# Two sums over expert rows: the last token tile on other engines, and what is asked for earlier

### What does this kernel compute?

```
for i in range(DEPTH):                                   # DEPTH = 2
    ...
    x = layer_norm(ALPHA * x + moe(x, router_w, router_b, exp_w_gate[i], exp_w_up[i], exp_w_down[i]),
                   ln_g[i, 1], ln_b[i, 1])
```

### Which lines change?

- The gathers of the first tile's rows (two per layer) are issued at the end of the expert stage, behind the wait for its last stores. The index tiles of the routing stage are kept and used, so the copies of the positions at the start of the sum stage go.
- The second layer's gain and shift vectors, broadcast to 128 rows, are loaded at the start of its expert stage's loop.
- The last tile no longer goes through TensorE: ScalarE multiplies x by ALPHA and the two gathered rows by their weights, and GpSimd adds them in SBUF.
- The other three tiles have two PSUM banks each. Each tile's transposes go to its own banks, the last tile's to the remaining two.
- ScalarE evaluates one Sqrt on a constant at the start of the stage.
- The order of column copies and roots on ScalarE and VectorE is new, and each layer has one more clearing of semaphores and one more barrier at its end.

```diff
-        g, b = (st.sb("g", [P, D]), st.sb("b", [P, D])) if second else (None, None)
+        rows = [[keep.row0[n]] + [st.sb(f"row{n}{t}", [P, D]) for t in range(1, NT)] for n in range(2)]
+        idx, (g, b) = keep.idx, keep.vecs or (None, None)
...
+        scaled, diag = st.sb("scaled", [P, P]), [st.sb(f"diag{n}", [P, LAST, P]) for n in range(2)]
         over = st.sb("over", [P, NT, P]) if second else None
-        s_ps = [[st.ps(f"s{r}{q}") for q in range(2)] for r in range(SUMS)]
+        s_ps = [[st.ps(f"s{t}{q}") for q in range(2)] for t in range(LAST)]
...
+        turned = s_ps + [t_ps]
+        vec_in, gb_in = st.sem("vec_in"), keep.vecs_in
...
+        got = [keep.got0] + [st.sem(f"got{t}") for t in range(1, NT)]
+        sum_ready, x_scaled, weighed, x_ready = st.sem("sum_ready"), st.sem("x_scaled"), st.sem("weighed"), st.sem("x_ready")
...
-                if second:
-                    sp.dma_start(g[:], bcast_rows(gain)).then_inc(gb_in, 16)
-                    sp.dma_start(b[:], bcast_rows(shift)).then_inc(gb_in, 16)
...
-                pool.wait_ge(idx_ready, 1)
-                for t in range(NT):
+                for t in range(1, NT):
                     for n in range(2):
                         pool.indirect_dma_start(out=rows[n][t][:], out_offset=None, in_=y,
                                                 in_offset=bass.IndirectOffsetOnAxis(ap=idx[n][:, t:t + 1], axis=0)) \
                             .then_inc(got[t], 16)
+                pool.wait_ge(x_scaled, 1)
+                for n in range(2):
+                    pool.wait_ge(weighed, n + 1)
+                    add = nc.gpsimd.tensor_tensor(x[:, LAST, :], x[:, LAST, :], rows[n][LAST][:], ALU.add)
+                    nc.gpsimd.drain()
+                add.then_inc(x_ready, 1)
...
             def _(pe):
                 def kept(t):
-                    if t >= SUMS:
-                        pe.wait_ge(sum_taken, t - SUMS + 1)
                     for q, cut in enumerate(halves):
-                        nc.tensor.matmul(s_ps[t % SUMS][q][:], keep[:], x[:, t, cut], start=True, stop=False)
+                        nc.tensor.matmul(s_ps[t][q][:], scaled[:], x[:, t, cut], start=True, stop=False)
...
                             pe.wait_ge(hat_ready, n + 1)
                         elif r == 0:
                             pe.wait_ge(over_ready, t + 1)
-                        if n >= 2:
-                            before = sum(on_dve(m) == on_dve(n - 2) for m in range(n - 1))
-                            pe.wait_ge(dve_done if on_dve(n - 2) else act_done, before)
...
-                            part, f = t_ps[r][:, c * P:(c + 1) * P], (4 * r + c) * P
+                            part, f = turned[t][r][:, c * P:(c + 1) * P], (4 * r + c) * P
                             if second is None:
...
                 n_c = len(vecs) * KD
-                pe.wait_ge(keep_ready, 1)
-                for t in range(SUMS):
+                pe.wait_ge(scaled_ready, 1)
+                for t in range(LAST):
                     kept(t)
                 pe.wait_ge(vec_in, 16 * len(vecs))
                 nc.tensor.transpose(t_ps[1][:, 0:n_c], crow[:], ident[0:n_c, 0:n_c]).then_inc(c_turned, 1)
                 pe.wait_ge(diag_ready, 1)
-                for t in range(SUMS):
-                    total(t)
+                total(0)
+                total(1)
                 if second is None:
                     turn(0)
-                kept(SUMS)
-                total(SUMS)
+                total(2)
                 for t in range(1 if second is None else 0, NT):
                     turn(t)
...
                 def spread(t):
-                    for q in range(2):
-                        dve.wait_ge(sum_ready, 2 * t + q + 1)
-                        V.bn_stats(stats[:, t, q, :], s_ps[t % SUMS][q][:])
+                    for q, cut in enumerate(halves):
+                        if t < LAST:
+                            dve.wait_ge(sum_ready, 2 * t + q + 1)
+                        else:
+                            dve.wait_ge(x_ready, 1)
+                        V.bn_stats(stats[:, t, q, :], s_ps[t][q][:] if t < LAST else x[:, t, cut])
...
                     for q, cut in enumerate(halves):
-                        V.scalar_tensor_tensor(x[:, t, cut], s_ps[t % SUMS][q][:], m, g[:, cut], ALU.subtract, ALU.mult)
-                    V.drain().then_inc(sum_taken, 1)
+                        V.scalar_tensor_tensor(x[:, t, cut], s_ps[t][q][:] if t < LAST else x[:, t, cut], m, g[:, cut],
+                                               ALU.subtract, ALU.mult)
+                    V.drain()
                     V.scalar_tensor_tensor(x[:, t, :], x[:, t, :], r, b[:], ALU.mult, ALU.add).then_inc(y_ready, 1)
...
-                V.tensor_copy(idx[0][:], posA[:])
-                V.tensor_copy(idx[1][:], posB[:])
-                V.drain().then_inc(idx_ready, 1)
-                V.tensor_scalar(keep[:], ident[:], ALPHA, None, ALU.mult).then_inc(keep_ready, 1)
-                V.memset(eps[:], EPS2)
-                for t in range(NT):
...
+                V.tensor_scalar(scaled[:], ident[:], ALPHA, None, ALU.mult).then_inc(scaled_ready, 1)
+                V.memset(eps[:], EPS2).then_inc(eps_ready, 1)
+                for t in range(LAST):
...
-                    if t == 2:
-                        columns(0)
-                columns(1)
-                columns(2)
+                    if second is None and t:
+                        columns(t - 1)
                 if second:
+                    columns(NT - 2)
                     again(NT - 1)
                 columns(NT - 1)
...
                 def hat(t):
                     act.wait_ge(rs_ready, t + 1)
                     for q, cut in enumerate(halves):
-                        nc.scalar.activation(x[:, t, cut], s_ps[t % SUMS][q][:], ACT.Identity, bias=nmr[:, t:t + 1],
-                                             scale=rstd[:, t:t + 1]).then_inc(hat_ready, 1)
-                    nc.scalar.drain().then_inc(sum_taken, 1)
+                        nc.scalar.activation(x[:, t, cut], s_ps[t][q][:] if t < LAST else x[:, t, cut], ACT.Identity,
+                                             bias=nmr[:, t:t + 1], scale=rstd[:, t:t + 1]).then_inc(hat_ready, 1)
...
+                def columns(t, r):
+                    n = 2 * t + r
+                    if on_dve(n):
+                        return
+                    act.wait_ge(t_ready, n + 1)
...
+                def weigh():
+                    act.wait_ge(got[LAST], 32)
+                    for n, w in enumerate((wA, wB)):
+                        nc.scalar.activation(rows[n][LAST][:], rows[n][LAST][:], ACT.Copy, scale=w[:, LAST:NT]).then_inc(weighed, 1)
+
+                nc.scalar.activation(x[:, LAST, :], x[:, LAST, :], ACT.Copy, scale=ALPHA).then_inc(x_scaled, 1)
+                act.wait_ge(eps_ready, 1)
+                nc.scalar.activation(warm[:], eps[:], ACT.Sqrt)
                 act.wait_ge(cols_ready, 1)
-                for t in range(NT):
-                    root(t)
-                    if second is None:
-                        hat(t)
-                        if t == 2:
-                            columns(0)
-                    else:
-                        if t:
-                            columns(t - 1)
-                        square(t)
-                for t in range(1 if second is None else NT - 1, NT):
-                    columns(t)
+                root(0)
+                if second is None:
+                    hat(0)
+                    root(1)
+                    hat(1)
+                    weigh()
+                    columns(0, 0)
+                    root(2)
+                    hat(2)
+                    columns(1, 0)
+                    root(3)
+                    hat(3)
+                    columns(2, 0)
+                    columns(3, 0)
+                else:
+                    square(0)
+                    root(1)
+                    weigh()
+                    columns(0, 0)
+                    square(1)
+                    root(2)
+                    columns(0, 1)
+                    columns(1, 0)
+                    square(2)
+                    root(3)
+                    columns(1, 1)
+                    columns(2, 0)
+                    square(3)
+                    columns(3, 0)
...
+                keep.load(sp)
...
+                pool.wait_ge(last_out, 16 * 12)
+                for n in range(2):
+                    pool.indirect_dma_start(out=keep.row0[n][:], out_offset=None, in_=y_dram,
+                                            in_offset=bass.IndirectOffsetOnAxis(ap=keep.idx[n][:, 0:1], axis=0)).then_inc(keep.got0, 16)
...
+class SumRows:
+
+    def __init__(self, nc, i, hold, norm):
+        sb = lambda n, shape, dt=F32: hold.enter_context(nc.sbuf_tensor(f"sum{i}_{n}", shape, dt))
```

(93 more changed lines are left out.)

### Where does the old version spend its time?

How to read it: one execution, slowest core, us unless ns; L and a number is a source line. 1 busy time by engine, 2 the same in 40 slices (tenths; PEclk the granted TensorE clock), 3 DMA queues, 4 the chain that set the end, 5 groups by cost and what they waited for, 6 DMA issues and landing times. The chain is left out here.

```text
span 3408.2 us, 40873 instructions
## 1 busy us (share of the span) xinstructions
PE 3050.8 (90%) x15195; PEld 1424.4 (42%) x15195; DVE 1764.9 (52%) x3808; ACT 633.8 (19%) x1348; POOL 348.5 (10%) x439
## 2 busy tenths in 40 slices
PE   7888799989987999799999999898699988898887
PEld 5445433334554333454444444665432332333232
DVE  6523488732343888339999910564333242424334
ACT  1134112122321111200100110453110100101011
POOL 0113111110222111010000000123100000000000
PEclk9989799989987999799999999999799999999998
DMA  7965399840042999343335245863399999999996
GB/s 263 251 216 218 133 396 394 349 132 31 13 173 96 349 400 404 133 160 120 110 121 149 97 162 175 300 215 152 158 384 428 429 428 429 428 429 429 428 428 291
DMA packets 188225, 886.19 MB, mean 260 GB/s; under 512 B 32120, under 2 KB 71936, under 8 KB 151760
## 3 DMA queue, kind: packets, MB, share of 16 engines
q1 hardware_dynamic: 156464, 794.98, 59.4%
q0 software_dynamic: 28288, 77.91, 6.5%
q10 hardware_dynamic: 3360, 11.80, 1.1%
HBM read 803.59 MB, written 80.99 MB: 260 GB/s over the span
## 5 line engine op out<-in xcount | busy, mean ns | idle before, releaser
L3384 PE MATMUL ec_gu<-ec_ring,ec_xg 128*64 128x512 f32 x2032 | 484.2, 622 | 92.7 <-DVE xT L3465 56.7
L245 PE MATMUL proj_ps<-xT,proj_w 128*128 128x512 f32 x992 | 430.7, 596 | 0.0
L245 PE MATMUL proj_ps<-proj_w,xT 128*128 128x512 f32 (+2 forms) x896 | 358.3, 562 | 6.6 <-DMA proj_w<-in_w_in 4.1
L3384 PEld LDWEIGHTS ec_gu<-ec_ring,ec_xg 128*64 128x64 f32 x2032 | 151.9, 143 | 412.6 <-issue 317.9
L245 PEld LDWEIGHTS proj_ps<-xT,proj_w 128*128 128x128 f32 x992 | 189.4, 191 | 237.5 <-issue 237.0
L245 PEld LDWEIGHTS proj_ps<-proj_w,xT 128*128 128x128 f32 x896 | 171.3, 192 | 191.6 <-issue 157.3
L1497 DVE STREAM_TRANSPOSE moe_xg<-moe_xs 32x256 f32<-32x256 f32 x360 | 229.1, 637 | 38.9 <-DMA moe_xs<-slots 33.5
L1436 PE MATMUL moe_gu_ps<-moe_w,moe_xg 128*64 128x512 f32 x1024 | 231.8, 606 | 10.7 <-DVEq L1486 4.8
L3404 PE MATMUL ec_yp<-ec_ring,ec_hT 128*64 128x512 f32 x1024 | 225.8, 597 | 9.5 <-issue 6.6
L274 ACT ACTIVATE proj_o<-proj_ps 128x512 f32<-128x512 f32 (+1 forms) x120 | 70.9, 590 | 611.6 <-PE proj_ps L245 611.6
L3545 ACT ACTIVATE xT<-ec_gu 64x512 f32<-64x512 f32 x64 | 37.8, 591 | 757.3 <-PE ec_gu L3384 756.1
(11 more groups left out here) (527 smaller groups left out, 3626.4 us busy)
## 6 DMA issues: line engine op xcount, KB each, us to landing
ec_ring<-in_w_up SPq DMA_DIRECT2D x64, 2048.0 KB
ec_ring<-in_w_down SPq DMA_DIRECT2D x64, 2048.0 KB
ec_ring<-in_w_gate SPq DMA_DIRECT2D x63, 2048.0 KB
moe_w<-in_exp_w_gate SPq DMA_DIRECT2D x32, 2048.0 KB, 13.0
moe_w<-in_exp_w_up SPq DMA_DIRECT2D x32, 2048.0 KB, 17.0
moe_w<-in_exp_w_down SPq DMA_DIRECT2D x32, 2048.0 KB, 19.9
proj_w<-in_w_in SPq DMA_DIRECT2D x22, 2048.0 KB, 10.9
proj_w<-in_w_ada SPq DMA_DIRECT2D x16, 1536.0 KB
```

The source lines that it names most:

```text
L245: mm = nc.tensor.matmul(bank[0:jb["op"], 0:jb["ow"]], lhs, rhs, start=(k == 0), stop=(k == nk - 1))
L3384: mm = nc.tensor.matmul(gu_ps[n][half, :], xg[:, k, c0:c0 + CAP], w[m][:, j * D_FF + n * 512:j * D_FF + (n + 1) * 512], start=(k == 0), st ...
```

### What were the times without the change?

| | us |
|---|---|
| time before, median of 3 runs | 3403.5 |
| the profiled execution's own time | 3409.9 |
| its span in the trace | 3408.2 |
| PE busy (90% of the span) | 3050.8 |
| DVE busy (52%) | 1764.9 |
| ACT busy (19%) | 633.8 |
| POOL busy (10%) | 348.5 |
| first sum stage: first VectorE work, ScalarE's and VectorE's last column copies end, next stage's first matmul | 689.8, 724.7 and 725.4, 726.4 |
| second sum stage: the same | 1385.2, 1435.6 and 1437.2, 1438.2 |
| last store of the expert rows issued, first and second layer | 686.8, 1382.2 |

### What was predicted before the run?

Both sum stages were taken as short engine-to-engine chains, ended by the last tile's way through. Sum: -15.5 + 2 x 2.6 + 0.5, about 10 us less; 3393.5 us predicted, 8 times in 10 between 3387 and 3400.

### Did it help?

Run time stayed within half a per cent, up by 0.42%.

The changed kernel takes 3419.4 us (median of 6 runs, 3415.3 to 3422.3), the kernel before beside it 3403.7: ratio 1.0042, 95% interval 1.0032 to 1.0052. It is 15.8 us slower; 10 us faster was forecast. The profiled execution after has a span of 3420.0 us, against 3408.2.

A forecast was written before the change was run, and what follows sets the result against it.

The forecast's parts named there:

- the price of the early gathers: End of each expert stage: GpSimd issues two gathers before the closing barrier, 1.0 us each and 0.3 between, about 2.4 us per layer.
- The stated counter-case: Gathers hold the barrier until they land, some 6 us more per layer; additions 2 to 3 us slower; about 3409 us; no chance stated.
- rows and vectors that are there at the start: Second sum stage: TensorE's 2.3 us wait for the first gathered rows goes, counted within the 11.5 us saved.
- 11.5 had been worked out: Second sum stage: last column copy ends about 40 us after the ALPHA identity is begun, where it was 51.6; 11.5 us less.
- 0.4 for the dropped index copies: Each layer: dropping the index copies saves 0.4 us, set against the gathers' issue of about 2.4 us.
- 4 and 0.4 were expected: First sum stage: 4 us less without table-load wait and fourth tile on TensorE; 0.4 us less for dropped index copies.
- The added barrier: One more barrier in each layer, costing perhaps 0.6 us.
- The 1 MB of vectors: Second expert stage: loading the vectors' 1 MB there costs up to 1 us.

### Why was the prediction wrong?

**The main cause.** Issuing the first tile's two gathers at the end of each expert stage put GpSimd's closing drain behind the last stores, in everybody's way. That drain takes 6.93 us for the 84 DMAs that GpSimd has issued in the stage, and in the kernel before it ran from 671.9 to 678.8 us, hidden under the last blocks' matmuls. With the gathers ahead of it in GpSimd's program it cannot begin before they are issued. All engines then wait at the stage's end for 10.4 us in the first layer and 10.3 in the second, and the time from the last store's issue to the first work of the sum stage grows from 3.0 and 2.9 us to 13.4 and 13.1. With the two gathers alone put back into the sum stage the kernel took 3399.8 us instead of 3419.4 (0.9983 of the kernel before beside it instead of 1.0042). With them alone moved early in the kernel before, it took 3425.8 instead of 3405.9.

**The step that failed** is the price of the early gathers. The forecast put it at GpSimd's issue alone, 2.4 us per layer, read from the gathers' rows; it was 10.4 us, 16 us more over the two layers. Issue, 2.3 us, was sized right. What was missed is what stands behind it: the drain. The profile's page shows no drains, since it counts no sequencer instructions as busy, but the instructions of the block's own line in the trace would have shown 6.93 us on GpSimd. The stated counter-case, that the barrier waits for the gathers' landing and the time is about 3409 us, had the right place and a part of the mechanism: issue and landing alone would have held 7.0 us, and the drain's own work on its 86 entries made it 10.4. That this work is a cost apart from the landing, three runs show. A kernel with semaphores alone at the stage's end started its sum stage 2.7 us after the last store, but then paused 7.7 us at GpSimd's next drain, between the two additions, and took 3411.7 us. One more drain placed where GpSimd idles took that to 3400.9 us. In the changed kernel, whose stage end keeps its drain, the same line gave 3413.3 us, with 7.0 us left at the stage's end, where landing is indeed what it waits for: the drain ends 0.1 us after it.

**Asking for both early was not needed.** The forecast counted rows and vectors that are there at the start among the second stage's savings. With the gathers put back the stages took 33.4 and 42.1 us, with early rows 33.9 and 41.9: once the vectors' loads are out of their way, the rows land while TensorE forms the kept part for 8 us. The wait was real, and either one of the two takes it away: with the rows alone early in the kernel before, the second sum stage went from 53.1 to 49.3 us, and with neither early in the changed kernel TensorE waited 1.1 us and the stage took 44.4. That last kernel still took 3399.5 us, no more than with the vectors early.

**The sum stages came out about as forecast.** From first VectorE work to the last column copy the second stage went from 52.0 to 40.1 us (11.9 less; 11.5 had been worked out, and 0.4 for the dropped index copies), the first from 35.6 to 32.5 (3.1 less, where 4 and 0.4 were expected). Of the kernel before there is one trace, and not all of the second stage's gain need be the new order: the mean granted clock of TensorE in that stage was 0.72 of 2.4 GHz before and 0.86 after, and with neither rows nor vectors early it was 0.77. What the clock gave of the 11.9 us was not isolated. The added barrier cost 0.4 and 0.8 us, near the 0.6 that was put in. The 1 MB of vectors, up to 1 us in the sum, was probably put too low: the second expert stage, from its first matmul on moe_gu_ps to the last store issued, took 280.1 to 281.8 us in the three traces without these loads and 282.6 to 283.7 in the five with them, about 2 us more.

**What stays open.** The four stretches around the sum stages give +6.6 us, the two spans differ by 11.8 and the medians by 15.8. Between the spans and the four stretches the rest is 0.2 us ahead of them, 1.0 between the two layers' stretches, where the vectors' loads have their part, and 3.9 behind the second sum stage, in stages that the change does not touch; that last stretch took 1969.9 to 1976.1 us in the traces of the eight kernels here, so 3.9 is within what varies. Between the spans and the medians, the profiled execution of the kernel before stood 6.2 us above its median, and that of the kernel after 2.5 above its own. For the same reason the kernel with the gathers put back gains 14.3 us in the traces' sum stages but only 6.0 in the medians: the gain read from the one trace of the kernel before may be too large, and how much of it lasts from run to run was not isolated. Nor is it shown why 86 entries kept the drain 0.8 us longer than the rate of the others gives.

### What carries over to other kernels?

Before putting work on GpSimd at the end of a stage, look at the drain of the block's own line: how long it takes, and under what it is hidden. A drain that runs unseen while its engine has nothing to do comes into everybody's way as soon as one late instruction stands ahead of it. Where GpSimd has issued many DMAs, a drain of its own at an idle place takes the cost out of sight. And a load is worth asking for early only if someone still waits for it when the rest of the change is in: here the rows were in time once the vectors' loads no longer stood ahead of them.

### What did the runs show of the hardware?

- GpSimd's drain after the expert stage's stores costs about 82.5 ns for each DMA that it issued since the last drain, even when all of them have landed: 6.93 us for 84 in the kernel before and in the four runs where it stands alone. With 92, 8 and 6 entries the pause between two additions was 7.69, 0.81 and 0.65 us. The rate is not the same everywhere: in the kernel before the drains that end the two projection stages took 2.84 us for 34 DMAs, 83.5 ns each, and 1.86 us for 54, only 34.5 ns each. What sets it was not tried.
- It also waits for what is still under way: with the earlier entries worked off, it ended 0.1 us after the last landing in both layers (696.22 after 696.10, 1395.55 after 1395.43).
- VectorE's 128x1024 operation with gain and shift took 2.97 us once in the changed kernel's second stage, where GpSimd's addition ran beside it (1423.77 to 1426.12), and 1.28 in the kernel before:

```profile
L1057 DVE SCALAR_TENSOR_TENSOR x<-x,exp_rstd,sum_b x4: 1283/1284/2973, 1419.3 to 1436.2; 128x1024 f32<-128x1024 f32 x4
```

The Trainium skill, "SBUF — State Buffer", section "SBUF: two separate sides", says that VectorE operations with two SBUF inputs and GpSimd operations that read SBUF lock each other out for the length of an instruction. The trace agrees: the operation began at 1424.23 and ended at 1427.20, 1.1 us after the addition.
